# Expert gate weights of fourteen pairs in 4 MB transfers, with the ring of ten buffers side by side

### What does this kernel compute?

```python
logits = t @ w_router + b_router
top_v, top_i = lax.top_k(logits, TOP_K)          # 4 of 32
gates = jax.nn.softmax(top_v, axis=-1)
...
gu = xb @ w_gate_up[ei] + b_gate_up[ei]          # (1024, 2048) for each expert
gate = jnp.minimum(gu[:, :D_FF], 7.0)
up = jnp.clip(gu[:, D_FF:], -7.0, 7.0)
act = gate * jax.nn.sigmoid(gate * 1.702)
y = ((up + 1.0) * act) @ w_down[ei] + b_down[ei] # (1024, 1024) for each expert
```

### What was edited?

Four things change. The gate chunks of pairs 1 to 14 come by transfers of 4 MB: one transfer brings two successive K steps of one expert, 32 KB per partition, into two neighbouring buffers. For these pairs TensorE raises `chunk_free` by 2 after the second step of such a group, four buffers at once. The arena is laid out anew, so that all ten buffers lie side by side, and the first ten loads go to them in another order. The loops over pairs are written out in SyncE's and TensorE's programs. Pairs 0 and 15, and all down chunks, keep transfers of 2 MB.

```diff
-        slot = low[0:4] + [at(spare0 + SLOT * j, SLOT) for j in range(3)] + low[4:6] + [at(late0, SLOT)]
-        assert len(slot) == NSLOT and spare0 + 3 * SLOT <= ARENA
+        where = [late0 + SLOT * j for j in (2, 3, 8, 9, 4, 5, 6, 7, 0, 1)]
+        slot = [at(w, SLOT) for w in where]
...
+        def wide(n, c):
+            return 0 < n < NP - 1 and c < 8
+
+        def freed(i):
+
+            n, c = divmod(i, 12)
+            return 12 * n + (4 * (c // 4) + 4 if wide(n, c) else 2 * (c // 2) + 2)
+
+        def landed(i):
+
+            return 16 * sum(j % NSLOT == i % NSLOT and not (wide(*divmod(j, 12)) and j % 2) for j in range(i + 1))
...
-            def refill(p, r, rounds):
+            def refill(n):
 
                 for c in range(12):
-                    i = 12 * r + c
-                    if i >= NSLOT:
-                        sp.wait_ge(chunk_free, rounds * 60 + i - NSLOT + 2 - i % 2)
-                        load(p, c, slot[i % NSLOT], in_chunk[i % NSLOT])
-
-            for c in range(4):
-                sp.wait_ge(gab_done, c + 1)
+                    i = 12 * n + c
+                    if i < NSLOT:
+                        continue
+                    if wide(n, c):
+                        if c % 2 == 0:
+                            sp.wait_ge(chunk_free, freed(i - NSLOT + 1))
+                            e, m = c // 2 % 2, 2 * (c // 4)
+                            sp.dma_start(at(where[i % NSLOT], 2 * SLOT).rearrange("p (e c n) -> p e c n", e=1, c=2),
+                                         gu_rows[:, 2 * n + e:2 * n + e + 1, m:m + 2, :]).then_inc(in_chunk[i % NSLOT], 16)
+                    else:
+                        sp.wait_ge(chunk_free, freed(i - NSLOT))
+                        load(n, c, slot[i % NSLOT], in_chunk[i % NSLOT])
+
+            for done, c in enumerate((9, 0, 1, 4)):
+                sp.wait_ge(gab_done, done + 1)
                 load(0, c, slot[c], in_chunk[c])
...
-            for c in range(4, 7):
+            for c in (2, 3, 7):
                 load(0, c, slot[c], in_chunk[c])
-            for n in range(2):
-                sp.wait_ge(wo_done, n + 1)
-                load(0, 7 + n, slot[7 + n], in_chunk[7 + n])
+            for done, c in enumerate((5, 6)):
+                sp.wait_ge(wo_done, done + 1)
+                load(0, c, slot[c], in_chunk[c])
             sp.wait_ge(top_ready, 1)
-            load(0, 9, slot[9], in_chunk[9])
-            refill(0, 0, 0)
-            with sp.Fori(0, 2) as g:
-                for r in range(1, 6):
-                    refill(g * 5 + r, r, g)
-            for r in range(1, 6):
-                refill(10 + r, r, 2)
+            load(0, 8, slot[8], in_chunk[8])
+            for n in range(NP):
+                refill(n)
...
-            def ring(r, rounds):
+            def ring(n):
 
                 def chunk(c):
-                    i = 12 * r + c
-                    s = i % NSLOT
-                    pe.wait_ge(in_chunk[s], rounds * 96 + 16 * (i // NSLOT + 1))
-                    return slot[s]
+                    if wide(n, c):
+                        step, e = divmod(c, 2)
+                        i = 12 * n + 4 * (step // 2) + 2 * e
+                        pe.wait_ge(in_chunk[i % NSLOT], landed(i))
+                        return slot[(i + step % 2) % NSLOT]
+                    i = 12 * n + c
+                    pe.wait_ge(in_chunk[i % NSLOT], landed(i))
+                    return slot[i % NSLOT]
                 return chunk
...
             def pair(n, chunk, extra, ahead, first=False, last=False):
+                joint = not (extra or first or last)
...
-                            if j == 7:
-                                m.then_inc(chunk_free, 1)
+                            if j == 7 and (c % 2 or not joint):
+                                m.then_inc(chunk_free, 2 if joint else 1)
...
-            pair(0, ring(0, 0), False, True, first=True)
-            with pe.Fori(0, 2) as g:
-                for r in range(1, 6):
-                    pair(g * 5 + r, ring(r, g), False, True)
-            for r in range(1, 6):
-                pair(10 + r, ring(r, 2), False, r < 5, last=r == 5)
+            for n in range(NP):
+                pair(n, ring(n), False, n < NP - 1, first=n == 0, last=n == NP - 1)
```

More of the change, by code:

```diff
@@ L89, in take @@
             return start
+        x = at(take(NT * D), NT * D).rearrange("p (t d) -> p t d", t=NT)
+        hT0 = take(KD * T)
+        hT = at(hT0, KD * T).rearrange("p (k t) -> p k t", k=KD)
+        TQ = TM + 24
+        start = take(KD * TQ)
+        zT = at(start, 4 * T).rearrange("p (k t) -> p k t", k=4)
+        zsq0 = start + 4 * T
+        zsq = at(zsq0, 4 * T).rearrange("p (k t) -> p k t", k=4)
+        mT = at(start, KD * TQ).rearrange("p (k t) -> p k t", k=KD)
+        pool0 = take(G * 256)
+        w_pool = at(pool0, G * 256).rearrange("p (g n) -> p g n", g=G)
+        start = take(3 * T)
+        bc0 = start
+        r_bc = at(start, 2 * T).rearrange("p (k t) -> p k t", k=2)
+        rope_q = at(start + 2 * T, T)
+        metaT = at(start, 2 * SEQ).rearrange("p (u q) -> p u q", u=2)[0:META, :, :]
+        con0 = take(NCONST)
+        const = {k: at(con0 + s, n) for k, (s, n) in CONST.items()}
+        ones = at(take(P), P)
+        small = at(take(64), 64)
+        start = take(NT * D)
+        xn = at(start, NT * D).rearrange("p (t d) -> p t d", t=NT)
+        x_in = xn
+        vals = xn
+        h2 = xn
+        late0 = start + 2 * D
+        start = take(CT * H * NO)
+        norm2_g = at(start, D)
+        w_ukT = at(start, CT * H * NO).rearrange("p (k n) -> p k n", k=CT)
+        start = take(CT * H * P)
+        w_uv = at(start, CT * H * P).rearrange("p (h k v) -> p h k v", h=H, k=CT)
+        w_rt = at(start, KD * NE).rearrange("p (k e) -> p k e", k=KD)
+        b_rt = at(start + KD * NE, NE)
         ring0 = take(NLOW * SLOT)
@@ L113, in build @@
         w_p = low[5].rearrange("p (k n) -> p k n", k=KD)
[L116 to L149, removed]
+        assert ring0 == late0 + SLOT
         spare0 = top[0]
@@ L199, in build @@
         assert scratch[0] <= cache0 + NBUF * PAGES * (C + R)
-        slot = low[0:4] + [at(spare0 + SLOT * j, SLOT) for j in range(3)] + low[4:6] + [at(late0, SLOT)]
-        assert len(slot) == NSLOT and spare0 + 3 * SLOT <= ARENA
+        where = [late0 + SLOT * j for j in (2, 3, 8, 9, 4, 5, 6, 7, 0, 1)]
+        slot = [at(w, SLOT) for w in where]
+        assert len(slot) == NSLOT and late0 + NSLOT * SLOT <= ARENA and spare0 == late0 + 7 * SLOT
         xg = at(pool0, KD * P).rearrange("p (k s) -> p k s", k=KD)
@@ L390, in _ @@
             sp.dma_start(b_down, a["b_down"][0]).then_inc(in_bias, 16)
-            for c in range(4, 7):
+            for c in (2, 3, 7):
                 load(0, c, slot[c], in_chunk[c])
-            for n in range(2):
-                sp.wait_ge(wo_done, n + 1)
-                load(0, 7 + n, slot[7 + n], in_chunk[7 + n])
+            for done, c in enumerate((5, 6)):
+                sp.wait_ge(wo_done, done + 1)
+                load(0, c, slot[c], in_chunk[c])
             sp.wait_ge(top_ready, 1)
-            load(0, 9, slot[9], in_chunk[9])
-            refill(0, 0, 0)
-            with sp.Fori(0, 2) as g:
-                for r in range(1, 6):
-                    refill(g * 5 + r, r, g)
-            for r in range(1, 6):
-                refill(10 + r, r, 2)
-            sp.wait_ge(chunk_free, 12 * (NP - 1) + 4)
+            load(0, 8, slot[8], in_chunk[8])
+            for n in range(NP):
+                refill(n)
+            sp.wait_ge(chunk_free, freed(12 * (NP - 1) + 2))
             sp.dma_start(final_g, a["final_norm_g"].rearrange("(a n) -> a n", a=1).to_broadcast([P, D])
@@ L921, in gather @@
                 m.then_inc(pe_gather, 1)
-            def uses(s):
-                return 12 * NP // NSLOT + (s < 12 * NP % NSLOT)
-            def ring(r, rounds):
+            def ring(n):
                 def chunk(c):
-                    i = 12 * r + c
-                    s = i % NSLOT
-                    pe.wait_ge(in_chunk[s], rounds * 96 + 16 * (i // NSLOT + 1))
-                    return slot[s]
+                    if wide(n, c):
[6 more added lines that the diff above has]
+                    return slot[i % NSLOT]
                 return chunk
@@ L938, in chunk @@
                     s = EXTRA[c % 6]
-                    pe.wait_ge(in_chunk[s], m * 32 + 16 * (uses(s) + c // 6 + 1))
+                    last_use = 12 * NP - NSLOT + (s - 12 * NP) % NSLOT
+                    pe.wait_ge(in_chunk[s], m * 32 + landed(last_use) + 16 * (c // 6 + 1))
                     return slot[s]
```

### What did one profiled run look like?

The page is one execution under the profiler, slowest core; times in us unless marked ns, Lnnn a source line. Parts: engine busy times, 40 slices in busy tenths (PEclk is TensorE's granted clock), DMA queues, the critical chain, the costliest instruction groups (busy, mean ns, idle before and its releaser), DMA issues.

```text
span 1253.0 us, 14465 instructions
## 1 busy us (share of the span) xinstructions
PE 1153.7 (92%) x5975; PEld 543.3 (43%) x5975; DVE 325.8 (26%) x573; ACT 159.5 (13%) x316; POOL 39.3 (3%) x62
## 2 busy tenths in 40 slices
PE   5999999999999999999889989898988988898996
PEld 3766767755443443434333433333343434243422
DVE  2244445643221321213031211212121212130213
ACT  2224422212110100101010100000000101010102
POOL 3051100000000000000000000000000000000000
PEclk9999999999999999999999999999999999999999
DMA  9356461368599999999999999999999999999993
GB/s 316 114 199 234 177 197 72 135 239 332 208 428 428 428 427 427 427 429 426 427 428 427 428 427 427 428 427 428 426 427 428 430 426 426 429 427 429 427 428 141
DMA packets 46824, 449.11 MB, mean 358 GB/s; under 512 B 4514, under 2 KB 14286, under 8 KB 21029
## 3 DMA queue, kind: packets, MB, share of 16 engines
q1 hardware_dynamic: 44645, 428.75, 82.3%
q0 software_dynamic: 1792, 18.88, 4.0%
q10 hardware_dynamic: 328, 0.60, 0.2%
HBM read 446.76 MB, written 1.68 MB: 358 GB/s over the span
## 4 chain that ended last, share of the span: by engine, by line
PE 59%; DMA 35%; DVE 2%; ACT 2%; issue 1%; SPq 0%; DVEq 0%; ACTq 0%
DMA arena<-in_w_down 19%; PE ps L965 18%; DMA arena<-in_w_gate_up 15%; PE ps L1017 12%; PE ps L802 5%; PE ps L919 3%; PE ps L641 2%; PE ps L1029 2%; PE ps L785 2%; PE ps L522 1%; PE ps L659 1%; PE ps L568 1%; PE ps L682 1%; ACT arena L1063 1%; DVE arena L1674 1%
## 5 line engine op out<-in xcount | busy, mean ns | idle before, releaser
L965 PE MATMUL ps<-arena 128*64 128x512 f32 x2048 | 463.9, 607 | 54.0 <-DMA arena<-in_w_gate_up 49.1
L965 PEld LDWEIGHTS ps<-arena 128*64 128x64 f32 x2048 | 158.4, 140 | 347.8 <-issue 341.8
L1017 PE MATMUL ps<-arena 128*64 128x512 f32 x1024 | 227.2, 598 | 9.8 <-DMA arena<-in_w_down 5.7
L1063 ACT ACTIVATE arena<-ps 128x512 f32<-128x512 f32 (+11 forms) x177 | 94.6, 554 | 404.3 <-PE ps L1017 218.6
L1017 PEld LDWEIGHTS ps<-arena 128*64 128x64 f32 x1024 | 76.6, 137 | 150.0 <-issue 143.7
L1637 DVE TENSOR_SCALAR arena<-ps 128x512 f32<-128x512 f32 x32 | 22.1, 691 | 456.4 <-PE ps L965 456.4
L1226 ACT ACTIVATE arena<-arena 128x512 f32<-128x512 f32 x32 | 20.2, 630 | 531.5 <-DVE arena L1637 531.5
L1669 DVE SCALAR_TENSOR_TENSOR arena<-arena 72x1024 f32<-72x1024 f32 x15 | 19.2, 1281 | 227.2 <-ACT arena L1063 227.2
L919 PEld LDWEIGHTS ps<-arena 128*128 128x128 f32 x512 | 58.4, 192 | 13.1 <-issue 12.2
L919 PE MATMUL ps<-arena 128*128 128x128 f32 x512 | 61.4, 278 | 0.1
L802 PE MATMUL ps<-arena 128*128 128x264 f32 x256 | 59.6, 387 | 0.0
(11 more groups left out here) (287 smaller groups left out, 683.0 us busy)
## 6 DMA issues: line engine op xcount, KB each, us to landing
arena<-in_w_gate_up SPq DMA_DIRECT2D x128, 2048.0 KB, 36.4
arena<-in_w_down SPq DMA_DIRECT2D x64, 2048.0 KB, 36.5
arena<-in_w_in SPq DMA_DIRECT2D x8, 1024.0 KB, 9.5
arena<-in_w_out SPq DMA_DIRECT2D x2, 2048.0 KB, 11.7
arena<-in_w_in SPq DMA_DIRECT2D x2, 1088.0 KB, 13.0
arena<-in_w_in SPq DMA_DIRECT2D x1, 2048.0 KB, 25.1
arena<-in_x_prompt SPq DMA_DIRECT2D x3, 512.0 KB
arena<-in_consts SPq DMA_DIRECT2D x1, 1046.5 KB, 8.2
```

What stands on the lines that cost most here:

```text
L965: m = mm(ps[SL * e:SL * e + SL, b, :], xg[:, 2 * c + kk, SL * e:SL * e + SL], w[e][:, kk, b, :], start=(c == 0 and kk == 0), stop=(c == 3 ...
L1017: m = mm(ps[SL * e:SL * e + SL, u, :], hidT[:, 4 * c + kk, SL * e:SL * e + SL], w[e][:, kk, u, :], start=(c == 0 and kk == 0), stop=(c == ...
L1063: return act.activation(out, in_, ACT.Copy)
```

### How fast was the old version?

| | |
|---|---|
| time, median of 3 runs | 1254.55 us (1254.14 to 1254.93) |
| profiled execution: its own time, its span | 1254.82 us, 1253.0 us |
| TensorE (PE) matmul busy | 1153.7 us, 92% |
| moved by DMA | 449.11 MB, 358 GB/s over the span |
| DMA rate in the slices from 345 to 1222 us | 426 to 430 GB/s, DMA engines busy 9 tenths or more |
| gate steps (L965), 2048 matmuls | 463.9 us busy, 54.0 us idle before them, 49.1 of it waiting for `in_w_gate_up` |
| down steps (L1017), 1024 matmuls | 227.2 us busy, 9.8 us idle before them, 5.7 of it waiting for `in_w_down` |
| a chunk's transfer, issue to landing | 36.4 us median |

### Did it help?

New time over old: 1.0065, so slower.

The changed kernel takes 1263.95 us (median of 6, 1259.87 to 1265.27) against 1255.07 us (1254.14 to 1256.72) for the kernel before: 1.0065 times as long, 95% interval 1.0053 to 1.0077, so 8.9 us slower. The profiled execution is the quickest of the six: 1259.87 us, with a span of 1258.1 us.

The account below looks back on a forecast made before the run. From 335 us on the transfers of the expert weights were taken to bound the kernel, with TensorE waiting for chunks. The sum was 1254.5 + 6.5 + 4.5 - 3.5 = 1262 us, range 1254.5 to 1268.

Parts of the forecast that it names:

- a stop of the transfers: Pair 1's joined steps free buffers at 398.2, chunk 22 due at 393.0: stop of 5 us plus transfer start, 6.5 us.
- a late last pair: Pair 14's second group lands at 1155.1 us, so pair 15 starts at 1192.2 instead of 1184.62: end 4.5 us later.
- a higher transfer rate: Gate bytes of 14 pairs take 549 us; 32 KB packets at 436 GB/s would save 10 us, 3.5 taken.
- layout, order of the first loads, written-out pairs: Of these the prediction named only the written-out loops: they remove TensorE fetch gaps that the stream hides; no term in the sum.
- The strongest way to the other side: 32 KB packets at 436 GB/s save 10 us and the stop is 3 us: 1252 us; chance of faster 0.13.

### Why was the prediction right?

The forecast was 1262 us, slower, from a stop of the transfers (6.5 us), a late last pair (4.5 us) and a higher transfer rate (3.5 us back). Measured were 1263.95 us, 8.9 us above the kernel before. The three terms, each by a kernel that lacks it:

| step of the forecast | forecast | measured | how |
|---|---|---|---|
| transfers stop in pair 1, since four buffers come free at once | +6.5 | +7.0 | pair 1 back to 2 MB: 1263.95 to 1256.97 us |
| the last pair starts late, since pair 14's last two gate steps wait for four chunks together | +4.5 | +5.4 | pair 14 back to 2 MB as well: 1256.97 to 1251.56 us |
| packets of 32 KB move faster | -3.5 | -2.8 to -3.5 | pairs 2 to 13 wide, 1251.56 us, against the same layout with none wide, 1254.36, and against the kernel before, 1255.05; each 4 MB transfer cut in two: 1263.95 to 1266.94 us, 3.0 |
| layout, order of the first loads, written-out pairs | 0 | 0 | these alone: 1254.36 us, 0.9983 to 1.0003 of before |

The -3.5 is what is left of the change, so that the column adds up is no proof of it; the other two figures of that row are.

The main cause of the loss is the joint release of four buffers, and in it the one stop that it makes. The expert weights come as a stream at 428 GB/s that sets the end. In pair 1 of the kernel before, a buffer came free at 390.1 us and its next transfer was due at 393, when the transfers before it were through: a margin of 3 us. The change held it until TensorE had done two steps, 397.8 us. The stream fell to 233 and then 52 GB/s in the windows from 390 to 400 us and lost 6.5 us of traffic (6.8 in a second trace). From 420 us on the engines read busy throughout, 1.00 of their time from 600 to 1100 us, so that but for the packets' slightly higher rate nothing could be caught up. With pair 1 freed step by step the gap was gone and so were 7.0 us. The forecast had read release and due time from the timeline (its 398.2 is 398.1 by its rows); the 1.3 us that it added for the start of a transfer stood on no row.

The second cause is at the other end. In the changed kernel a pair's first two gate steps wait for four chunks together, and its last two for the next four. In mid-stream this costs nothing: with pairs 2 to 13 wide the kernel is faster than the one before. Behind the last wide pair, 14, it shows: the chunks of the last pair have landed before TensorE asks for them, so the late start runs through to the end but for the waits that it takes up. The last pair began at 1193.62 instead of 1184.62 us, the stop included; 3.7 us of this were taken up, since it no longer waited for its own chunks (0.54, 1.62 and 1.53 us before). With pair 1 alone back to 2 MB it began at 1190.17 us, with pairs 1 and 14 at 1181.03.

This term was somewhat too small, and the traces suggest why: the forecast took TensorE's steps at full clock. Of two traced executions of the changed kernel, one found the clock at its lower level after a wait of 4.24 us for the last wide group, and took 16.84 us for two steps; in the other these took 13.97. That and two slow down steps explain 4.2 of the 5.4 us between them. With pair 1 alone back to 2 MB the traced execution had the slow steps too (16.81 us), with pair 14 as well it had neither the wait nor the slow steps (13.9). But five matmuls put into that wait did not lower the median (1264.31 against 1264.67 us), so how much of the median's loss is clock stays open.

The rate came out as forecast by luck: 3.5 was a guess between nothing and the 10 us that one window of 5 us with 436 GB/s would give. In the changed kernel such windows read 400 and 472 GB/s next to each other, while 500 us of the stream average 430 against 427 before: a short window is no bound. The Trainium skill, "DMA: Bandwidth & Descriptors", section "Where 436 GB/s comes from", puts the ceiling of the sixteen ports at 435 GB/s; the averages here, 427 to 430, stay under it, though above the about 358 GB/s that the same section says binds a transfer from HBM. The Trainium skill, same page, section "Why small descriptors are slow (HBM only)", gives about three cycles of overhead for each packet and 32 bytes of descriptors for each operation. An estimate by that section of the Trainium skill: 16 KB are 512 cycles of 32 bytes, 516 with both, and doubling them saves 2 of 516, or 2.1 us of the 549 that the gate bytes of 14 pairs take; the runs show 2.8 to 3.5.

The strongest way to the other side, 1252 us with 32 KB packets at 436 GB/s and a stop of 3 us, did not come about: the stop was as long as the timeline said, and the rate was 430. But with the two costs taken away the same packets gave 1251.56 us, 0.9972 of the kernel before (0.9961 to 0.9984).

### What carries over to other kernels?

A larger transfer is also a larger unit for freeing buffers and for starting work. Before joining transfers in a ring, find the place where the stream has the least margin (here the first pair after the ring has filled, with 3 us between a buffer's release and the moment its reload is due) and the last unit that nothing behind it hides, and keep those fine-grained. Where a stream sets the end, a stop in it is lost in full, however early: here one at 393 us cost 7.0 us at 1264.

### What did the runs show of the hardware?

Doubling packets that were already 16 KB per partition raised a saturated stream from 427 to 430 GB/s over 500 us, under 1%; with the same order of loads cut back to 16 KB it was 428. The run-to-run spread was wider in the changed kernel: 1254.14 to 1256.72 us for the kernel before and 1259.87 to 1265.27 for the changed one. Between two traces of the latter, 4.2 of 5.4 us are steps at the lower clock, and its two quickest executions of twelve are the two with the highest mean granted clock (0.978 against 0.973 to 0.975); that longer waits of TensorE make the spread is not shown.
